# The loop over the two layers of a hybrid decoder step written out, with constant waits

**Profile.** How to read it: one execution, slowest core, us unless ns; L and a number is a source line. 1 busy time by engine, 2 the same in 40 slices (tenths; PEclk the granted TensorE clock), 3 DMA queues, 4 the chain that set the end, 5 groups by cost and what they waited for, 6 DMA issues and landing times.

```text
span 3490.4 us, 66373 instructions
## 1 busy us (share of the span) xinstructions
PE 3264.5 (94%) x23775; PEld 3055.9 (88%) x23775; DVE 1921.2 (55%) x3351; ACT 1338.9 (38%) x1641; POOL 379.5 (11%) x465
## 2 busy tenths in 40 slices
PE   5999899899999999999889988979899999999995
PEld 5999566689999999999879975649899999999994
DVE  5574555346654665466356645454666446645654
ACT  2453555433432333233235535553344333333331
POOL 2000544110000000000020025530200000000000
PEclk8999898899999999999989999999899999999997
DMA  5442698634444444444434437985344444444441
GB/s 154 137 129 91 209 292 284 217 122 133 148 146 155 145 151 150 145 155 132 126 117 133 133 116 220 323 280 169 108 150 145 155 145 151 149 146 155 144 135 44
DMA packets 467566, 553.41 MB, mean 159 GB/s; under 512 B 20044, under 2 KB 413869, under 8 KB 466625
## 3 DMA queue, kind: packets, MB, share of 16 engines
q1 hardware_dynamic: 436354, 461.42, 41.5%
q0 software_dynamic: 26112, 88.93, 8.1%
q10 hardware_dynamic: 4898, 0.55, 0.1%
HBM read 534.46 MB, written 16.38 MB: 158 GB/s over the span
## 4 chain that ended last, share of the span: by engine, by line
PE 86%; issue 4%; DVE 3%; ACT 2%; DMA 1%; POOLq 1%; POOL 1%; DVEq 1%; ACTq 0%
PE ps L937 25%; PE ps L938 25%; PE ps L939 25%; PE ps L1122 2%; PE ps L1163 2%; PE ps L1132 1%; PE ps L1295 1%; PE ps L1283 1%; PE ps L1277 1%; DVE hl L1416 0%; POOLq L516 0%; POOLq L502 0%; DMA xrow<-in_x_sample 0%; PE ps L975 0%; ACT wz L804 0%
## 5 line engine op out<-in xcount | busy, mean ns | idle before, releaser
L1374 DVE TENSOR_TENSOR wl<-raw,wh 128x1024 fp32r<-128x1024 f32 (+1 forms) x752 | 897.5, 1202 | 1100.7 <-ACT wh L659 1093.7
L659 ACT ACTIVATE wh<-raw 128x1024 fp32r<-128x1024 f32 (+1 forms) x752 | 781.4, 1042 | 1680.2 <-PE ps L939 1677.7
L937 PE MATMUL ps<-hh,wh 128*128 128x320 f32 x4224 | 1318.4, 312 | 21.8 <-DVE hl L1416 18.2
L939 PE MATMUL ps<-hh,wl 128*128 128x320 f32 x4224 | 1312.5, 311 | 0.0
L938 PE MATMUL ps<-hl,wh 128*128 128x320 f32 x4096 | 1273.3, 311 | 0.0
L937 PEld LDWEIGHTS ps<-hh,wh 128*128 128x128 f32 x4224 | 799.5, 189 | 30.7 <-DVE hl L1416 23.5
L939 PEld LDWEIGHTS ps<-hh,wl 128*128 128x128 f32 x4224 | 799.8, 189 | 0.0
L938 PEld LDWEIGHTS ps<-hl,wh 128*128 128x128 f32 x4096 | 776.1, 189 | 0.0
L937 PE MATMUL ps<-ah,wh 128*128 128x320 f32 x1408 | 435.3, 309 | 0.1
L938 PE MATMUL ps<-al,wh 128*128 128x320 f32 x1408 | 435.1, 309 | 0.0
L939 PE MATMUL ps<-ah,wl 128*128 128x320 f32 x1408 | 435.1, 309 | 0.0
(11 more groups left out here) (321 smaller groups left out, 3030.5 us busy)
## 6 DMA issues: line engine op xcount, KB each, us to landing
raw<-in_w_gate SPq DMA_DIRECT2D x88, 1024.0 KB, 5.1
raw<-in_w_up SPq DMA_DIRECT2D x88, 1024.0 KB, 5.1
raw<-in_w_in SPq DMA_DIRECT2D x72, 1024.0 KB, 5.2
kring<-in_cache_k SPq DMA_DIRECT2D x256, 256.0 KB, 4.2
vring<-in_cache_v POOLq DMA_DIRECT2D x256, 256.0 KB, 4.4
raw<-in_w_down SPq DMA_DIRECT2D x64, 1024.0 KB, 5.3
raw<-in_w_out SPq DMA_DIRECT2D x32, 1024.0 KB, 5.4
raw<-in_w_down SPq DMA_DIRECT2D x32, 768.0 KB, 4.6
```

The lines of the kernel that those rows point to most:

```text
L659: act.activation(wh[:, s % 2, half, :], raw[:, s, half, :], ACT.Copy).then_inc(hi_done, 1)
L937: pe.matmul(out, wh[:, s % 2, kk, w], hi(row), start=first, stop=False)
L939: mm = pe.matmul(out, wl[:, s % 2, kk, w], hi(row), start=False, stop=last)
L1374: dve.tensor_tensor(wl[:, s % 2, half, :], raw[:, s, half, :], wh[:, s % 2, half, :].bitcast(F32), ALU.subtract).then_inc(lo_done, 1)
```

**Old kernel.**

- time, median of 3 runs: 3483.42 us (3478.25 to 3485.31)
- the profiled execution: 3491.93 us, its span 3490.4 us
- instructions in the profile: 66373
- TensorE (PE) busy: 3264.5 us, 94%
- weight load (PEld) busy: 3055.9 us, 88%
- VectorE (DVE) busy: 1921.2 us, 55%
- ScalarE (ACT) busy: 1338.9 us, 38%
- GpSimd (POOL) busy: 379.5 us, 11%
- mean granted clock of TensorE: 0.959

**Computes.**

```python
D_MODEL = 2048; SEQ = 256; DEPTH = 2; DEC_BATCH = 8; DEC_SEQ = 8; PAST_LEN = 2048; PAGE_SIZE = 128; D_FF = 5632

def hybrid_layer(x, l, ...):
    h = rms_norm(x, norm1[l])
    q, k, v, z, xbc, dt_raw, xp = jnp.split(h @ w_in[l], SPLITS, axis=-1)
    o_sb = stick_breaking_attention(q, k_all, v_all, pos0, sb_bias[l])   # past keys: 16 pages a sequence, by page_table
    xbc_c = jax.nn.silu(causal_dwconv(conv_hist, xbc, ssd_conv_w[l], ssd_conv_b[l]))
    y_ssd, ssm_new = ssd_chunked(xs4, dt, a, bm, cm, ssm0)               # chunks of 128, one state a sequence
    y_ssd = rms_norm((y_ssd + d_skip * xs4) * jax.nn.silu(z), ssd_norm[l])
    y_pool, pool_new = multiscale_pool(xp, pool_hist, pos0, pool_w[l], pool_scale[l])
    x = x + jnp.concatenate([o_sb, y_ssd, y_pool], axis=-1) @ w_out[l]
    h2 = rms_norm(x, norm2[l])
    g_c = causal_dwconv(ffn_hist, h2 @ w_gate[l], ffn_conv_w[l], ffn_conv_b[l])
    return x + (jax.nn.silu(g_c) * (h2 @ w_up[l])) @ w_down[l]

for l in range(DEPTH): x = hybrid_layer(x, l, ...)                        # prompt and samples, then the final norm
```

**Change tried.** On every engine the hardware loop over the layers becomes a Python loop that writes the body out twice. The value of a wait is then a constant wherever no inner loop's index is in it, and so is a layer's part of a DRAM address. Each `alone` that the loop had made needful is removed, with the wait ahead of it kept. `alone` stays in the weight loads (`unit`) and in `ext_fill`, where an inner loop's index is left. The inner loops, the order of the work and the buffers are unchanged.

```diff
         def meet(eng, me, stage):
-            if not isinstance(stage, int):
-                alone(eng)
             eng.drain().then_inc(at_stage[me], 1)
             for other in at_stage:
                 if other != me:
                     eng.wait_ge(at_stage[other], stage)
-            if not isinstance(stage, int):
-                alone(eng)
...
         def written(eng, l, *step):
             b, n = USE[step]
             eng.wait_ge(mix_mm[b], l * USES[b] + (n + 1))
-            alone(eng)
...
         def read(eng, l, *step):
             b, n = USE[step]
             eng.wait_ge(mix_read[b], l * USES[b] + (n + 1))
-            alone(eng)
...
-            with sync.Fori(0, DEPTH) as l:
+            for l in range(DEPTH):
...
                         else:
                             sync.wait_ge(k_T, l * (CHUNKS * 8) + (slot + 1))
-                        alone(sync)
...
-            with pool.Fori(0, DEPTH) as l:
+            for l in range(DEPTH):
...
                     if q:
                         pool.wait_ge(v_used, l * (CHUNKS * 8) + (8 * (q - 1) + k + 1))
-                        alone(pool)
...
                     pool.wait_ge(blk_exp, l * 3 + blk + 1)
-                    alone(pool)
...
-            with act.Fori(0, DEPTH) as l:
+            for l in range(DEPTH):
...
-            with pe.Fori(0, DEPTH) as l:
+            for l in range(DEPTH):
...
                         else:
                             pe.wait_ge(n_out, l + 1)
-                        alone(pe)
...
                     if n:
                         pe.wait_ge(mix_read[b], l * USES[b] + n)
-                    alone(pe)
...
                         pe.wait_ge(s_loaded[i % 4], l * 32 + 16 * (i // 4 + 1))
-                        alone(pe)
...
-            with dve.Fori(0, DEPTH) as l:
+            for l in range(DEPTH):
...
                     dve.wait_ge(q_log, l * CHUNKS + (q + 1))
-                    alone(dve)
...
                     dve.wait_ge(c_exp, l * 12 + n + 1)
-                    alone(dve)
```

More of the change, by code:

```diff
@@ L824, in step @@
                             act.wait_ge(tail_stored, l * 96 + 64)
-                            alone(act)
                         act.activation(s1T[:, h * 512:(h + 1) * 512] if h < 2 else
```

**Estimate beforehand.** TensorE was taken to bound the projections, with the gain in the mixing stages. 3483 - 39 (mixing) - 3 (turn of the layer) = 3441 us, moved to 3446 us by leaning towards TensorE's bound; range 3405 to 3482 us.

**Effect.** Change in run time: -0.47%.

The kernel after took 3466.64 us (median of 8 runs, 3460.0 to 3475.49) against 3482.94 us before (8 runs). The ratio is 0.9953, interval 0.9942 to 0.9964: faster by 16 us, where 37 us were forecast, and less than the 27 us that the forecast's own small case and its turn of the layer add up to. Timed a second time it gave 0.9952 (0.9939 to 0.9966), 15 us.

What follows compares the result with a forecast made beforehand.

Steps and rivals of the forecast that it cites:

- small case: TensorE's page slots in the mixing stages: 0.09 us lost at each of 128 slots, 12 us a layer, 24 us in both.
- turn of the layer: Between the two layers, issue and ScalarE's ten small loads at line 717: 3 us counted as saved.
- The projections would not change: Lines 937 to 939, bound by TensorE, 1.8% issue: removing register arithmetic there buys almost nothing.
- A third of the 118 us: Mixing stages of both layers: of 118 us of issue and GpSimd queue time, a third goes, 39 us.
- The two kinds: Mixing stages: arithmetic on the layer's register and the increments, removed together, priced within the 39 us.
- The way to the other side: Instruction waits or earlier page loads cost the mixing stages 5% of 620 us, about 3510 us; slower 0.11.

**Why the prediction was right in its direction and wrong in its size.**

The change wins because it takes small semaphore instructions out of the mixing stages and the loop's jump out of the turn between the layers: 16 us of 3483, in two parts. About 5 us are the turn. About 11 us are left for the two mixing stages, mainly the small semaphore instructions, which fell from 849 to 410 in a stage. Written out on all engines with the increments put back (969 small instructions a stage, no plain register arithmetic) the kernel took 3476.7 us, ratio 0.9985 to the kernel before, which is little more than the turn; without them 3466.6 and 3468.9 us, ratio 0.9953 and 0.9952. With three at each place (2323 a stage) it took 3527.3 us. So these instructions cost time whatever the form of the waits. It matters where they stand: 384 more a stage ahead of GpSimd's value page loads alone cost 1.7 us, so those at the hand-offs between the engines are the likelier ones. The single increments are shown by the medians alone, since the one profile with them, of an execution 8 us below its kernel's median, has mixing stages of 294.6 and 294.9 us, as after. The tripled ones show in the profile too, with 313.6 and 315.0 us.

- **The projections would not change.** Right. The stretch from the first output product to the end of the feed-forward is 1077.8 us before and 1077.6 us after, although 1.8% of its chain, 19 us, had been called issue. All of that issue left the chain and no time went with it: TensorE's products, 97% of the chain, set the pace.

- **A third of the 118 us of issue and queue time in the mixing stages would go, 39 us.** This is the step that failed: it was some 11 us (16.3 or 15.4 us in all, less 4.7 us of the turn). The share of the chain was taken for time that can be had. In the traces issue went from 42 us to 16 us of the chain of the first mixing stage, so more than a third did leave. But the three groups of TensorE in the page slots rose from 90 to 110 us of the same chain, since they had run beside the queue work and became the last to be ready. And the third was a share without a count: the instructions that go number 439 small semaphore instructions and 739 register instructions a stage, on five queues that mostly work in parallel.

- **The two kinds were one term, and they aren't worth the same.** The doses give a price. 559 small instructions a stage more, on all engines, cost 8 to 10 us in two stages, about 8 ns each; 1913 more cost 58 to 61 us, about 15 ns each; 464 more on TensorE alone cost 26 to 28 us, about 28 ns each. The last two hold a fall of the granted clock as well. Compared with runs of the kernel after at a like clock (0.959 to 0.961) they come to 29 to 31 us, about 8 ns, and 15 to 17 us, about 17 ns each. By the first price the 439 that the change removes are worth 6 to 8 us, an estimate; 3 to 5 us of the 11 are then left for the register arithmetic, the addresses and chance. ScalarE written out alone drops 154 register instructions a stage and 2 of its 72 small semaphore instructions, and it gained 3.4 us, no more than the turn of the layer.

- **The granted clock, which the prediction left out.** It is in every one of these medians. Fitted over the runs whose clock is on record, of all kernels, a run is about 2 us longer for each 0.001 that its mean clock is lower. Brought to a clock of 0.962 by that, the kernel before takes 3483 us, the kernel after 3470, with the increments put back 3477, with TensorE's loop alone written out 3483, GpSimd's alone or all others about 3476; these are estimates, good to some 2 us. So some 13 us of the gain don't hang on the clock, and the loss with TensorE alone does. Why one kernel is granted less than another is open.

- **The small case, 0.09 us at each of TensorE's page slots, 24 us in all.** Wrong in kind. The prediction read the two spacings of the same transposes, 0.44 and 0.53 us, as register arithmetic. The 148 plain register instructions of TensorE in a mixing stage are gone after, and from the key transposes to the value products it is still 0.53 us:

```profile
499.64 0.60 PE L1094 MATMUL ps<-con,kring 128*128 128x128 f32 x4
500.17 0.43 PE L1134 MATMUL ps<-vring,wz 128*32 128x128 f32 x8
```

  Over all 216 such pairs in the two mixing stages the median spacing is 0.585 us before and 0.585 us after, and some 28% are at 0.53 us in both. From the key transposes to the products `ps<-con,tk`, the place with 0.44 us, the median is 0.437 us before and after. The spacing belongs to what follows. With TensorE's loop written out alone the kernel was even slower, 3487.8 us, ratio 1.0016 (1.0007 to 1.0025), at a mean granted clock of 0.9593 against 0.9621 in the kernel before. So the bound that pulled the forecast towards the middle was no bound.

- **3 us at the turn of the layer.** Right in place, a little small: the turn took 20.1 us before and 15.0 us after. 2.8 us are a gap at the head of ScalarE's layer loop, and 1.4 us are its ten loads, whose addresses no longer come from registers. The Trainium skill has the gap in "Runtime: NRT & Kernel Launch", section Instruction fetch mechanics: a taken branch to a target outside the two pages held must fetch it first. The trace agrees in that the 2.78 us stand there only where ScalarE has the loop; in the profile with ScalarE alone written out one of its ten loads took 2.79 us instead, and the turn was 19.4 us. At both waits the instruction queues started four packets, and in the turn of the kernel after none; that fetching is the cause was not tried.

- **The way to the other side, engines waiting for twice the code, or freed page loads colliding.** Neither came. The two instruction queues moved 105 and 97 packets before and 101 and 67 after, and the mixing stage of the kernel after moved 267 GB/s in 295 us where the kernel before moved 255 GB/s in 309 us.

The first reason that I formed after the result fell too: that GpSimd's pace of value page loads, 1.40 us before and 1.16 us after, set the stage. With that pace put back alone the kernel took 3470.6 us, 1.7 us over the kernel after. Its ratio to the kernel before is 0.9961, and the interval (0.9946 to 0.9975) leaves room for a small share. What does hold of it is that GpSimd matters: written out on GpSimd alone the kernel took 3474.2 us, on all the others 3474.7 us, each half of the gain. By which of GpSimd's waits its 8 us come is open; the other 40 increments, among them those at its hand-offs to TensorE (the decayed states, the weighted x, the pooled differences), and its register instructions are what is left, and they weren't tried apart. Nor were SyncE and VectorE written out alone. Open too is why the granted clock is lower when TensorE alone is relieved.

**What to carry to other kernels.**

A share called issue in the chain of waits is not a budget: look which engine is close behind, and in a stage where it would take over at once expect a small part of the share or, as in the projections here, nothing. Count the instructions that a change removes, by kind and by queue, before pricing them; small semaphore instructions in a tightly coupled stage cost about 8 ns each here over all queues at a like clock and 17 ns on TensorE's, about 15 and 28 ns with the fall of the clock that came with the large doses, while those ahead of GpSimd's page loads cost about 2 ns each (1.7 us for 768). Where a step between two kernels is below 10 us, multiply the suspected cost by three: the dose showed clearly what single profiles of a stage that varies by 7 us couldn't. Then compare runs at a like granted clock before taking a price from it.

**What the runs showed of the hardware.**

- An increment without any tile behind it held TensorE's queue for about 50 ns (37.3 us of semaphore instructions in a mixing stage for 718 against 14.3 us for 254), and GpSimd's for 17 ns (9.4 us for 553).
- Constant waits don't always ride on the instruction that they guard: 254 small semaphore instructions are left on TensorE in a mixing stage after the change. The Trainium skill has one reason for them in "Perfetto Trace Analysis", section Identifying Dependency Chains: an instruction that waits for several engines may have EventSemaphore instructions put ahead of it. The trace agrees at the key transposes of a page slot: one such instruction of 51 ns waits for one semaphore (line 1092), and the first weight load (line 1094) for another. How many of the 254 are of that kind wasn't counted.
- At the head of ScalarE's hardware loop, where it jumps back over a body of a whole layer, stood a gap of 2.78 us. It was 2.80 us with TensorE's loop alone written out and 2.95 us with GpSimd's alone, and gone wherever ScalarE's was.
- Runs of one kernel go with the granted clock: the kernel with the increments kept took 3468.8 us at a mean of 0.966 and 3486.7 us at 0.956.
- With the tripled increments the granted clock fell: a mean of 0.955 over five runs and 0.957 on TensorE alone, against 0.963 and 0.962 in the kernel after. By the medians an increment of the tripled dose cost 15 ns against 8 ns for a single one; at a like clock 6 to 8 ns both.
